# Pool averages from a rounded band matrix, with the values split into rounded part and remainder

### What is the reference?

```python
def multiscale_pool(p, w_group, scale):
    ...
    for g, w in enumerate(POOL_WINDOWS):          # (2, 4, 8, 16)
        cs_g = cs[:, :, g]                        # running sum over the tokens
        shifted = jnp.pad(cs_g[:, : s + 1 - w], ((0, 0), (w - 1, 0), (0, 0)))
        count = jnp.minimum(t + 1.0, float(w))[None, :, None]
        outs.append((cs_g[:, 1:] - shifted) / count - pf[:, :, g])
    pooled = jnp.stack(outs, axis=2)
    mixed = jnp.einsum("bsgc,gcd->bsgd", pooled, w_group.astype(jnp.float32))
    ...
```

### What does the change do?

The copies of `p0` and `p1` become a rounded part `vh` (ScalarE) and a remainder (VectorE), and the remainder frees the bank. The band matrix holds only whole sums and powers of two, with the first 16 columns left undivided, and ScalarE rounds it in its place to `FP`. A pool group is eight rounded multiplications instead of four in FP32. VectorE then scales the first 16 tokens of each group in PSUM, and ScalarE's rounding of the group waits for that.

```diff
+        FP = nc.alloc_sbuf_tensor_at("FP", [P, 4, 384], F32R, offset=nc.sbuf_base - 4 * 14080 + 4 * 4096)
...
-            q.wait_ge(*sig.at("ld_pm", 0))
+            q.wait_ge(*sig.at("xh", "band"))
             for c in (2 * g, 2 * g + 1):
                 o = 256 * (c % 2)
                 cols = slice(P * c, P * c + P)
-                mm(e, ps[b][:, o:o + 144], vn[:, 0, cols], pm[:, g, 0:144], start=c % 2 == 0, stop=False, skip=True)
-                last = mm(e, ps[b][:, o + 128:o + 256], vn[:, 1, cols], pm[:, g, 256:384], start=False, stop=True, skip=True)
+                low = slice(P * (c % 4), P * (c % 4) + P)
+                mm(e, ps[b][:, o:o + 144], vh[:, 0, cols], FP[:, g, 0:144], start=c % 2 == 0, stop=False, skip=True)
+                mm(e, ps[b][:, o:o + 144], v_low(0, c // 4)[:, low], FP[:, g, 0:144], start=False, stop=False, skip=True)
+                mm(e, ps[b][:, o + 128:o + 256], vh[:, 1, cols], FP[:, g, 256:384], start=False, stop=False, skip=True)
+                last = mm(e, ps[b][:, o + 128:o + 256], v_low(1, c // 4)[:, low], FP[:, g, 256:384], start=False, stop=True, skip=True)
...
         def scalar_pooled(e, q, g):
-            q.wait_ge(*banks.filled("pooled", g))
+            q.wait_ge(*sig.at("summed", "pool", g))
...
-            e.activation(vn[:, t, 512 * j:512 * j + 512], ps[banks.of[key, t]][:, :], ACT.Copy, bias=0.0,
-                         scale=rstd[:, t:t + 1]).then_inc(*banks.empty(key, t))
+            e.activation(vh[:, t, 512 * j:512 * j + 512], ps[banks.of[key, t]][:, :], ACT.Copy, bias=0.0,
+                         scale=rstd[:, t:t + 1]).then_inc(*sig.up("xh", key, t))
+
+        def vector_copied_low(e, q, key, j, t):
+            q.wait_ge(*sig.at("xh", key, t))
+            e.scalar_tensor_tensor(out=v_low(t, j), in0=ps[banks.of[key, t]][:, :], scalar=rstd[:, t:t + 1],
+                                   in1=vh[:, t, 512 * j:512 * j + 512].bitcast(F32), op0=ALU.mult,
+                                   op1=ALU.subtract).then_inc(*banks.empty(key, t))
+
+        def scalar_band(e, q):
+            q.wait_ge(*sig.at("ld_pm", 0))
+            e.copy(FP[:, :, 0:144], pm[:, :, 0:144])
+            e.copy(FP[:, :, 256:384], pm[:, :, 256:384]).then_inc(*sig.up("xh", "band"))
+
+        def vector_first_tokens(e, q, g):
+            o = halves(banks.of["pooled", g])[:, :, 0:16]
+            q.wait_ge(*banks.filled("pooled", g))
+            q.wait_ge(*sig.at("ld_pm", 0))
+            e.tensor_tensor(o, o, pm[:, g, 144:160].unsqueeze(1).to_broadcast([P, 2, 16]), ALU.mult).then_inc(*sig.up("summed", "pool", g))
...
                     hi(e, q, RU[f"p{j}"] + 4 + t)
+                    if (j, t) == (0, 1):
+                        scalar_band(e, q)
...
             lo(e, q, R0 + 3)
+            vector_copied_low(e, q, "p0", 0, 0)
             lo(e, q, RU["p0"] + 4)
+            vector_copied_low(e, q, "p0", 0, 1)
             lo(e, q, RU["p0"] + 5)
             vector_minus(e, q)
             vector_token_sums(e, q)
+            vector_copied_low(e, q, "p1", 1, 0)
             lo(e, q, RU["p1"] + 4)
+            vector_copied_low(e, q, "p1", 1, 1)
             lo(e, q, RU["p1"] + 5)
+            vector_first_tokens(e, q, 0)
             vector_token_sums_low(e, q)
             vector_pooled(e, q, 0)
             vector_gate(e, q, 1, 0, 0)
+            vector_first_tokens(e, q, 1)
             vector_pooled(e, q, 1)
             lo(e, q, RU["g10"] + 4)
+            vector_first_tokens(e, q, 2)
             vector_pooled(e, q, 2)
             vector_gate(e, q, 1, 0, 1)
+            vector_first_tokens(e, q, 3)
             vector_pooled(e, q, 3)
...
+        first = np.minimum(s[0:16] + 1.0, w)
+        pmat[0:16, g, 0:16] = (d[0:16, 0:16] >= 0) & (d[0:16, 0:16] < w)
+        pmat[0:16, g, 0:16] -= (d[0:16, 0:16] == 0) * first
+        pmat[:, g, 144:160] = 1.0 / first
```

More of the change, by code:

```diff
@@ L2283, in vector_pooled, with v_low @@
                             yh[:, 2 * g:2 * g + 2, :].bitcast(F32), ALU.subtract).then_inc(*banks.empty("pooled", g))
+        vh = fr(9728, 2, 1024)
+        def v_low(t, j):
+            return (fr(12544, 2, 512)[:, j, :] if t == 0 else (fr(13568, 512), FS[:, 4, :])[j])
         def scalar_copied(e, q, key, j, t):
```

### What does the profiler show before the change?

The page is one execution under the profiler, slowest core; times in us unless marked ns, Lnnn a source line. Parts: engine busy times, 40 slices in busy tenths (PEclk is TensorE's granted clock), DMA queues, the critical chain, the costliest instruction groups (busy, mean ns, idle before and its releaser), DMA issues.

```text
span 1191.7 us, 14699 instructions
## 1 busy us (share of the span) xinstructions
PE 1179.6 (99%) x5704; PEld 978.2 (82%) x5704; DVE 953.0 (80%) x1159; ACT 689.9 (58%) x827; POOL 167.2 (14%) x169
## 2 busy tenths in 40 slices
PE   9999999999999999999999999999999999999997
PEld 7777888888888888888888888888889888888886
DVE  6788798878778798877798878569987766988884
ACT  6775656666547666554565555657553445566652
POOL 2100132210200132210132120000000100222200
PEclk9999999999999999999999999999999999999999
DMA  9434565557333565556455555643475344555540
GB/s 340 167 134 162 183 247 181 181 176 277 128 137 112 207 214 179 188 197 218 153 198 184 202 212 183 268 180 125 181 279 172 136 168 175 189 203 182 188 176 36
DMA packets 32728, 220.91 MB, mean 185 GB/s; under 512 B 3761, under 2 KB 4273, under 8 KB 7058
## 3 DMA queue, kind: packets, MB, share of 16 engines
q1 hardware_dynamic: 32514, 219.77, 51.2%
q10 hardware_dynamic: 144, 0.20, 0.0%
HBM read 218.91 MB, written 1.05 MB: 185 GB/s over the span
## 4 chain that ended last, share of the span: by engine, by line
PE 96%; DVE 2%; issue 1%; DMA 0%; ACT 0%; SPq 0%; POOLq 0%; POOL 0%; DVEq 0%; ACTq 0%
PE ps L300 30%; PE ps L302 29%; PE ps L301 29%; PE ps L305 5%; PE ps L308 3%; DVE wlo L259 1%; DMA raw<-in_w 0%; DVE raw L2187 0%; ACT whi L252 0%; DVE AR L2231 0%; DVE h L467 0%; DVE AR L2818 0%; DVE st L1873 0%; SPq L2840 0%; DVE SG L2231 0%
## 5 line engine op out<-in xcount | busy, mean ns | idle before, releaser
L259 DVE SCALAR_TENSOR_TENSOR wlo<-raw,whi 128x2048 fp32r<-128x2048 f32 x164 | 374.9, 2293 | 77.7 <-ACT whi L252 50.3
L252 ACT CAST whi<-raw 128x2048 fp32r<-128x2048 f32 x166 | 317.4, 1915 | 177.1 <-PE ps L302 166.2
L300 PE MATMUL ps<-whi,xh 128*128 128x512 f32 x1000 | 394.5, 395 | 0.0
L302 PE MATMUL ps<-whi,xl 128*128 128x512 f32 x1000 | 389.9, 390 | 0.0
L301 PE MATMUL ps<-wlo,xh 128*128 128x512 f32 x1000 | 389.7, 390 | 0.0
L300 PEld LDWEIGHTS ps<-whi,xh 128*128 128x128 f32 x1000 | 187.7, 188 | 44.8 <-issue 1.7
L302 PEld LDWEIGHTS ps<-whi,xl 128*128 128x128 f32 x1000 | 187.7, 188 | 40.2
L301 PEld LDWEIGHTS ps<-wlo,xh 128*128 128x128 f32 x1000 | 187.9, 188 | 36.8
L300 PE MATMUL ps<-whi,yh 128*128 128x512 f32 x344 | 138.3, 402 | 0.0
L302 PE MATMUL ps<-whi,yl 128*128 128x512 f32 x344 | 134.5, 391 | 0.0
L301 PE MATMUL ps<-wlo,yh 128*128 128x512 f32 x344 | 134.1, 390 | 0.0
(11 more groups left out here) (292 smaller groups left out, 1452.6 us busy)
## 6 DMA issues: line engine op xcount, KB each, us to landing
raw<-in_w SPq DMA_DIRECT2D x198, 1024.0 KB, 4.8
raw<-in_w SPq DMA_DIRECT2D x4, 512.0 KB, 7.6
h<-in_x SPq DMA_DIRECT2D x4, 256.0 KB, 5.5
raw<-in_w SPq DMA_DIRECT2D x4, 256.0 KB, 5.2
AR<-in_b_pw SPq DMA_DIRECT2D x1, 1024.0 KB, 5.0
AR<-in_gate_bias SPq DMA_DIRECT2D x1, 1024.0 KB, 7.0
AR<-in_dft SPq DMA_DIRECT2D x1, 864.0 KB, 7.7
AR<-in_rmask SPq DMA_DIRECT2D x1, 768.0 KB, 8.9
```

Source lines behind the costliest of these rows:

```text
L252: e.copy(whi[:, v % S, :], raw_at(v)).then_inc(*sig.up("hi", v))
L259: e.scalar_tensor_tensor(out=wlo[:, v % S, :], in0=raw_at(v), scalar=1.0, in1=whi[:, v % S, :].bitcast(F32), op0=ALU.mult, op1=ALU.subtrac ...
L300: e.matmul(o, ah, bh, start=start, stop=False, skip_group_check=skip)
L302: return e.matmul(o, al, bh, start=False, stop=stop, skip_group_check=skip)
```

### What were the times without the change?

| what | before |
|---|---|
| time, median of 3 (lowest to highest) | 1191.55 us (1191.49 to 1192.54) |
| profiled execution: time, span | 1193.42 us, 1191.7 us |
| PE busy | 1179.6 us (99%) |
| DVE busy | 953.0 us (80%) |
| ACT busy | 689.9 us (58%) |
| DMA, mean over the span | 185 GB/s |
| the chain that ended last | PE 96%, DVE 2%, issue 1% |

### What happened to the run time?

New time over old: 1.0014, so close to no change.

| | before | after |
|---|---|---|
| time, median of 21 runs each on one chip (lowest to highest) | 1192.32 us (1190.98 to 1193.25) | 1193.65 us (1192.72 to 1194.90) |
| ratio after / before | | 1.0014, 95% interval 1.0008 to 1.0020 |
| profiled execution: time, span | 1193.42 us, 1191.7 us | 1192.89 us, 1191.2 us |
| PE busy | 1179.6 us | 1179.0 us |
| DVE busy | 953.0 us | 956.1 us |

The kernel became slower by 1.3 us in the medians (1193.65 - 1192.32), within 0.2% as forecast. The two profiled executions have their spans in the other order, for a reason that comes at the end; so the traces are compared by the starts in the stretch that changed, not by their spans.

The account below looks back on a forecast made before the run. The prediction took TensorE to bound the kernel, never idle in the stretch changed. Bank stall 0.9 us plus third-group scaling lag 0.9 us minus 0.3 us on multiplications gave about +1.5 us, or 1193.1 us, between 1191.9 and 1194.5.

Parts of the forecast that it names:

- The multiplications: TensorE, four pool groups: 32 rounded passes cost what 16 FP32 multiplications did; 0 to 0.1 us less each, 0.3 us in all.
- The bank: Pool projection: VectorE's remainder, queued behind the first of two splits, frees a bank late; TensorE stalls 0.9 us.
- The third group's scaling: VectorE: scaling behind a split, then ScalarE's rounding, move the subtraction and full queue back by 0.2 + 0.6 us.
- Where the lag is paid: Near 875 us: TensorE waits 2.1 us on VectorE's merge, so the VectorE queue's lag is paid there.
- The other side: Later buffers come free late, each lag paid once more: about 1194.8 us; slower by over 0.2% had chance 0.17.
- The sum: Whole kernel: 0.9 + 0.9 - 0.3, about +1.5 us, or 1193.1 us; chance 0.80 for within 0.2%.

### Why was the prediction right?

The kernel became slower by 1.3 us in the medians (1192.32 to 1193.65 us, ratio 1.0014, interval 1.0008 to 1.0020). The main cause is where two small operations stand in VectorE's fixed order, and not the work added. With both put ahead of the weight splits that they stood behind (a split is VectorE's remainder of a weight tile, 2.29 us), all added work kept, the kernel took 1191.42 us beside 1191.92 us for the kernel before (ratio 0.9997, interval 0.9988 to 1.0006). The full queue below is VectorE's work from about 801 us on, almost without a pause, up to its merge near 875 us, the operation that adds the parts of a product together and that TensorE waits for.

- **The multiplications.** The step was that a rounded pass costs what one of the two FP32 passes does, so that 32 rounded multiplications replace 16 in FP32 for nothing: 0.3 us less in all. The mechanism was right, the size less than half of that: the forecast went by the rows' durations, and these overlap (the eight FP32 passes of a group last 1.09 us in their row, but the next product starts 0.85 us behind their start). A group of eight passes took 0.85 us from its start to that of the next product in both kernels, 0.106 us a pass, and the step to the product after that shrank from 0.32 to 0.29 us (789.08 - 788.76, and 789.39 - 789.10). That is 0.03 us for each of four groups, 0.12 us. The page "TensorE: Matmul & The Clock Gate" of the Trainium skill, section "LDWEIGHTS (loading the stationary operand)", puts a weight load at its columns divided by 1.2 GHz, by estimate 107 ns for 128 columns. The trace's step of 0.106 us a pass is of that size; a load's own record is longer, and no run here shows that the load sets the step. The section "Weight-path perf modes" on the same page of the Trainium skill says that the fast weight load is not used for FP32 inputs. Here nothing was gained by leaving FP32: a load's record had a mean of 190 ns before and 191 to 192 ns after.
- **The bank.** The step was that VectorE's remainder frees the bank later than ScalarE's copy did, since it is queued behind a split of 2.29 us: a stall of 0.9 us. TensorE waited 0.68 us, and the two steps around its restart took 1.07 and 0.34 us where each takes 0.23, so 0.95 us were lost. The prediction added this to the time as it stood. But TensorE waits some 2 us for VectorE's merge later on, and by this reading, which no run tests by itself, a lag of TensorE alone would have gone into that wait. It counted because it came to VectorE as well, through ScalarE, which waits for TensorE's banks. With only that remainder put ahead of the split, TensorE's first pool group, ScalarE's next copy of a bank and VectorE's full queue each began 0.96 us sooner after the first product of the pool projection, and TensorE's return from the merge came 0.93 us sooner; the kernel took 1192.95 us, a ratio of 1.0006 to the kernel before.
- **The third group's scaling.** The step was that 0.2 us of scaling and 0.6 us of rounding by ScalarE, once done beside a split, now come behind it and push the full queue back by about 0.9 us. Scaling and rounding measured 0.19 and 0.60 us; with only the scaling put ahead of the split, that queue began 0.86 us sooner after the first product of the projection, and the kernel took 1192.83 us, a ratio of 1.0007. In the trace of that run only 0.39 us reached TensorE's return, since a weight landed late on the way and cost VectorE 0.44 us; with one move alone the times lie too near to that of the changed kernel to tell a cause, and it is the starts in the traces and the time with both moves that show it.
- **Where the lag is paid.** The step was that TensorE waits for VectorE's merge near 875 us in any case and so pays the queue's whole lag there. The wait stayed the same (2.06 us before, 2.02 us after, 2.00 to 2.04 us with the moves), and TensorE's return came 1.56 us later, counted from the projection's first product. So it is VectorE that sets the pace of this stretch, though TensorE is busy for 99% of the span. A new wait of 0.43 us for ScalarE, near 822 us, comes before that one and is covered by it: TensorE would have waited for the merge anyway.
- **The other side.** The feared way, that each lag is paid a second time through buffers that come free late, for 1194.8 us, did not come: behind the start of the full queue, the way to TensorE's return took 75.64 us before (117.30 - 41.66) and 75.44 us after (118.86 - 43.42).
- **The sum.** Forecast were +1.5 us, made of 0.9 + 0.9 - 0.3. The full queue began 1.76 us later: 0.96 us by the bank, 0.86 us by the scaling, and 0.06 us less by all else, as the trace with both moved shows. At TensorE's return +1.56 us were left, mostly since the trace of the kernel before lost 0.14 us to a weight's landing in between. The lowest times lie 1.74 us apart (1190.98 and 1192.72), the medians 1.3 us. Only the gain on TensorE was sized wrongly, and it is small. That the medians come within 0.2 us of the forecast is luck in part, as the runs of either kernel spread over 2 us. The forecast of 1193.1 us counted from 1191.55 us, a median of three runs; 21 runs gave 1192.32 us.

### What carries over to other kernels?

When an operation moves to another engine, or is added to one, look at what stands ahead of it in that engine's fixed order and at who waits for its end: 0.19 us of scaling delayed VectorE's whole queue by 0.86 us by standing behind a split of 2.29 us. An operation that frees a buffer or releases another engine belongs ahead of long work that nobody needs yet, above all where the engine idles until that work's own input comes. And before FP32 is replaced by several rounded products to save TensorE time, compare passes with passes at the width in use: at 128 to 144 columns, two rounded multiplications took as long as one FP32 multiplication had, 0.85 us for a group either way.

### What the hardware did that was not expected

In the profiled execution of the kernel before, TensorE's granted clock fell to its lower level (1.2 GHz) right behind the wait of 2.06 us on VectorE's merge, and was back at 2.4 GHz by about 879.7 us. The busy time of each engine in single stretches, the kernel before (columns: stretch in us, its length, then busy time and instructions of TensorE, its weight load, VectorE, ScalarE and GpSimd; granted clock, DMA share, GB/s):

```profile
873.90:876.00 2.10, 0.04 (x2) 0.02 (x1) 2.10 (x3) 1.61 (x2) 0.00 (x0) 1.00 1.01 425
876.00:879.70 3.70, 3.70 (x18) 3.70 (x19) 3.28 (x3) 2.87 (x2) 0.00 (x0) 0.54 1.02 423
```

and the changed kernel, behind its wait of 2.02 us:

```profile
877.00:880.70 3.70, 3.70 (x31) 3.70 (x32) 3.31 (x3) 1.57 (x2) 0.00 (x0) 1.00 1.02 425
```

In as much time TensorE did 18 multiplications at a clock of 0.54 and 31 at 1.00. At 0.12 us for each, the 13 that were missing are about 1.6 us. From TensorE's return to the end of the span it was 315.7 us in this trace and 314.1 to 314.2 us in the other four, so the fall cost 1.5 us. That is as much as the change costs. With it, and with a pool projection that began 0.58 us later (758.68 against 758.10 us), the profiled execution of the kernel before has the longer span (1191.7 against 1191.2 us). The traces with one or both moves show waits of 2.00 to 2.04 us at this place and no fall behind them; in these five traces the fall belongs to one execution of the kernel before, and not to the change.

The runs of one kernel spread over some 2 us (1190.98 to 1193.25 us before), and this spread goes with the clock. Of the 27 further runs of the kernel before, the eleven with a mean granted clock of 0.999 or 1.000 took 1190.71 to 1191.62 us, and the eight with 0.997 took 1191.92 to 1192.87 us. One such fall would lower the mean by 0.0014, by estimate from the stretch at 0.54 ((1 - 0.54) x 3.70 / 1191.7). At which place those runs lost their clock is not shown.
